# Moving the products of a head's values with its factors behind the last scores and the key sums, in an encoder layer kernel on 8 cores

## The chip, the cores and the metric

The kernel runs on all 8 cores of one Trainium2 chip. Each core computes one half (2048 rows) of one of the 4 sequences; the cores exchange nothing. The metric is the device time in microseconds of the slowest core. Three runs of the kernel before took 2724.0, 2818.24 and 3228.66 us (median 2818.24).

## The reference

One layer, hidden width 2048. `h` is the normed input; `proj = h @ w_in` gives the columns of three branches. Branch A, the one that matters here, is windowed attention with 12 query heads of width 128 on 4 key/value heads:

```
# for each block of 128 queries: keys of the block before, of itself, of the block after
scores = q . k / sqrt(128) + alibi                  # masked to |t - s| <= 128
probs  = softmax([scores, sink_h])[..., :-1]        # the sink's logit is only in the denominator
o_a    = (probs @ v) * silu(z_a)
merged = (o_a @ w_br_a) * g_a + (o_b @ w_br_b) * g_b + (o_c @ w_br_c) * g_c
x      = rmsnorm(x + merged @ w_out)
```

Branch B is a chunked gating unit, branch C attention of 4 heads to 256 memory tokens.

## The kernel before, in words

A core takes its 2048 rows in two halves (`tt` 0 and 1) of 1024. Activations lie transposed in `hT`. Weights come in chunks of 128x2048 through a ring of 8 buffers (`RG`), loaded by GpSimd's queue in the order in which TensorE uses them up; GpSimd waits for TensorE to be done with a chunk before it loads the next into its buffer (line 1302 issues the load).

`steps(tt)` writes out one order of work items. Each engine's program walks this one list and issues, for each item, its own part of it, so every engine executes its parts in the list's order. The part of the list that matters is 19 slots, `i` = 0 to 18. A slot weaves a main list (`slot_main`, projections) with a side list (`slot_side`, attention). `weave` spreads the side items evenly over the main items. In the slots 3 to 12 the side list holds work of three heads at once, and in the second half (slots 3 to 11) it has 15 items over 8 main ones:

- main: `("q", i, s, p)`, the query projection of head i: 8 items of four 512-column matmuls (line 499). ScalarE takes the result out after each half (line 830). In the first half slots 1 to 8 have four more items, which project the memory's keys, and slots 9 and 10 have eight.
- `("sc", i-1, pi)`, pi = 0 to 7: eight packs of scores of head i-1. TensorE multiplies keys and queries into one of two PSUM banks (line 637); ScalarE takes the exponential into one of four buffers `ef_of` (line 861); VectorE multiplies it by the decay into the head's bf16 table (line 1090). ScalarE may fill a buffer only after VectorE's product of four packs earlier.
- `("esum", i-1)`: VectorE adds the three key blocks of each query block in four instructions (lines 1108, 1110, 1115, 1117) into `ES`. The last raises `es_set`.
- `("den", i-2)`: TensorE waits for `es_set` (line 643) and sums `ES` over the keys in four 256-column matmuls (line 645). ScalarE adds the sink (line 872), VectorE takes the reciprocal (line 1122), and SyncE stores it to `row` in HBM (line 1400) and loads it back, broadcast to all partitions, into `GN` (line 1409).
- `("rbz", i-3)`: GpSimd multiplies this factor by the gate silu(z) in place (line 1321), after the row has come in.
- `("pv", i-3, s)`, s = 0, 1: TensorE multiplies the values with the table (line 655), each half into one of three PSUM banks that `den` also uses.
- `("pvm", i-3, s)`: VectorE multiplies this PSUM bank by the factors of `rbz` into `OT` and frees the bank (line 1128). Only VectorE has a part in it. This is the item that is moved.

In the second half a slot runs in this order (M is a main item):

```
M sc0 | M sc1 sc2 | M sc3 den | M rbz pv0 | M sc4 sc5 | M pv1 sc6 | M pvm0 pvm1 | M sc7 esum
```

The list of the next slot follows at once; its `den` is for the head whose `esum` ended this slot, and stands behind three main items and four packs of scores. In slots 13 and 14 the scores and sums are those of branch C (`csc`, `cesum`), four packs, with 16 main items. Each head's `esum` and `pvm` belong to different heads in one slot (i-1 and i-3).

Of the kernel before, what the change touches and what calls it, by code (L numbers as in the profile page):

```python
# [72 lines left out]
def slot_side(i):  # L73

    sc, den, pv = [], [], [[], [], [], []]
    if 1 <= i <= 12:
        sc = [("sc", i - 1, pi) for pi in range(8)]
    elif 13 <= i <= 16:
        sc = [("csc", i - 13, s, mb) for s in range(2) for mb in range(2)]
    if 2 <= i <= 13:  # L80
        den = [("den", i - 2)]
    elif 14 <= i <= 17:
        den = [("cden", i - 14)]
    last = [("esum", i - 1)] if 1 <= i <= 12 else [("cesum", i - 13)] if 13 <= i <= 16 else []
    if 3 <= i <= 14:
        h = i - 3
        pv = [[("rbz", h)], [("pv", h, 0)], [("pv", h, 1)], [("pvm", h, 0), ("pvm", h, 1)]]
    elif i >= 15:
        c = i - 15
        both = [("cpv", c, 0, 0), ("cpv", c, 0, 1), ("cpvm", c, 0, 0), ("cpvm", c, 0, 1),  # L90
                ("cpv", c, 1, 0), ("cpv", c, 1, 1), ("cpvm", c, 1, 0), ("cpvm", c, 1, 1)]
        return sc[:2] + den + sc[2:] + last + both
    q = len(sc) // 4
    return (sc[:2 * q] + den + pv[0] + pv[1] + sc[2 * q:3 * q] + pv[2] + sc[3 * q:4 * q - 1] + pv[3]
            + sc[4 * q - 1:] + last)

# [5 lines left out]
def steps(tt):  # L104
# [65 lines left out]
    for i in range(19):  # L170
        yield from weave(slot_main(tt, i), slot_side(i))
        if i == 14:
            for ch in range(24, 32):
                for s in range(2):
                    yield ("z", ch, s)
# [1390 lines left out]
```

## Time and profile before

| | |
|---|---|
| runs, us | 2724.0, 2818.24, 3228.66 |
| profiled execution, us | 2727.62 |
| its span on the slowest core (core 6), us | 2726.1 |
| spans of the 8 cores, us | 2708.5 to 2726.1 |
| TensorE matmul | 2658.4 us, 98% of the span |
| TensorE weight load | 1248.5 us, 46% |
| VectorE | 841.6 us, 31% |
| ScalarE | 620.5 us, 23% |
| GpSimd | 257.9 us, 9% |
| DMA | mean 105 GB/s |
| chain that ended last | TensorE 93%, VectorE 3%, DMA 2% |

Busy shares are means over the whole span; the slots with attention heads fill about 165 us of each half, from about 280 us and from about 1610 us after the span's start. In the timelines a row gives its start, its duration, the engine (PE is TensorE, DVE is VectorE, ACT is ScalarE, POOL is GpSimd), the line, the operation, `x` how many instructions are merged, and in brackets the idle time before it with what ended it.

### The profile page before, as it was taken

How to read it: one execution, taken by the hardware profiler on the slowest of the kernel's cores; microseconds unless marked ns; L12 is line 12 of the kernel's file. 1: busy time of each engine (PE TensorE's matmuls, PEld its weight loads, DVE VectorE, ACT ScalarE, POOL GpSimd, SP SyncE). 2: the span in 40 equal slices, each digit the busy share in tenths (PEclk: the TensorE clock that was granted, in tenths of full speed). 3: DMA queues.
4: the chain of work that ended last, by engine and by line, in shares of the span. 5: the costliest groups of instructions: out<-in, count | busy, mean ns of one | idle time of the engine just before them, and what ended most of it. 6: DMA issues, size and time to landing. Idle time of an engine off the chain costs nothing.

```text
span 2726.1 us, 34544 instructions; the slowest of 8 cores (2708.5 to 2726.1 us)
## 1 busy us (share of the span) xinstructions
PE 2658.4 (98%) x12593; PEld 1248.5 (46%) x12845; DVE 841.6 (31%) x1450; ACT 620.5 (23%) x1194; POOL 257.9 (9%) x413
## 2 busy tenths in 40 slices
PE   7999999999999999999999998899999999999998
PEld 3444554444444444444444444444444444444443
DVE  6230674133522112222440027704153211211224
ACT  3221443242111111110221134423311111111113
POOL 0001222000000000000001002210000000000000
PEclk9999999999999999999999998999999999999999
DMA  9745777435455554446978443453554454444596
GB/s 213 161 77 96 141 124 129 78 67 92 75 108 108 109 98 76 75 78 127 269 154 155 77 78 78 86 85 63 89 81 71 77 78 76 75 75 76 77 204 152
DMA packets 82164, 286.88 MB, mean 105 GB/s; under 512 B 9168, under 2 KB 9552, under 8 KB 80720
## 3 DMA queue, kind: packets, MB, share of 16 engines
q0 software_dynamic: 55440, 201.74, 46.3%
q1 hardware_dynamic: 26560, 82.91, 10.8%
q8 instruction: 107, 1.75, 0.3%
q14 instruction: 57, 0.47, 0.1%
HBM read 469.44 MB, written 16.91 MB: 178 GB/s over the span
## 4 chain that ended last, share of the span: by engine, by line
PE 93%; DVE 3%; DMA 2%; issue 1%; ACT 0%; POOL 0%; SPq 0%; DVEq 0%; ACTq 0%; POOLq 0%
PE ps L499 89%; PE ps L655 1%; DMA OT<-xs 1%; PE ps L637 1%; PE ps L645 1%; PE ps L684 1%; PE ps L675 1%; DMA RG<-wall 0%; PE ps L707 0%; DVE hT L975 0%; DVE ES L1108 0%; DVE ES L1110 0%; DVE ES L1117 0%; ACT OT L861 0%; DMA row<-IV 0%
## 5 line engine op out<-in xcount | busy, mean ns | idle before, releaser
L499 PE MATMUL ps<-hT,RG 128*128 128x512 bf16 (+1 forms) x7198 | 1638.9, 380 | 12.2 <-ACT AR L892 1.9
L499 PEld LDWEIGHTS ps<-hT,RG 128*128 128x128 bf16 x7360 | 718.9, 98 | 839.4 <-issue 13.7
L499 PE MATMUL ps<-OT,RG 128*128 128x512 bf16 x2009 | 455.8, 379 | 2.1
L1302 POOL DMA_DIRECT2D RG<-wall x376 | 200.3, 536 | 2287.7 <-PE ps L499 2183.0
L1221 DVE TENSOR_TENSOR GN<-ps,GN 128x512 f32<-128x512 f32 x192 | 132.8, 692 | 831.3 <-PE ps L499 812.3
L921 ACT ACTIVATE GN<-ps 128x512 f32<-128x512 f32 x192 | 113.7, 596 | 887.8 <-PE ps L499 887.8
L499 PEld LDWEIGHTS ps<-OT,RG 128*128 128x128 bf16 x2048 | 200.2, 98 | 240.7
L499 PE MATMUL ps<-RG,hT 128*128 128x512 bf16 x986 | 223.2, 380 | 1.2
L499 PE MATMUL ps<-RG,AR 128*128 128x512 bf16 x783 | 172.1, 379 | 1.6 <-DVE AR L1228 0.7
L1090 DVE SCALAR_TENSOR_TENSOR AR<-OT 128x384 bf16<-128x384 f32 (+2 forms) x152 | 79.0, 557 | 262.3 <-ACT OT L861 261.8
L499 PEld LDWEIGHTS ps<-RG,hT 128*128 128x128 bf16 x1008 | 98.9, 98 | 119.5 <-issue 2.0
L803 ACT ACTIVATE OT<-ps 128x512 bf16<-128x512 f32 x128 | 76.4, 597 | 335.3 <-PE ps L499 329.8
L499 PEld LDWEIGHTS ps<-RG,AR 128*128 128x128 bf16 x800 | 78.1, 98 | 95.4 <-issue 1.7
L861 ACT ACTIVATE OT<-ps 128x384 f32<-128x384 f32 (+1 forms) x192 | 90.3, 482 | 92.0 <-PE ps L637 89.1
L939 ACT ACTIVATE HX<-OT 128x512 bf16<-128x512 f32 x64 | 40.3, 630 | 174.4 <-DVE OT L1254 173.5
L1254 DVE TENSOR_TENSOR OT<-ps,OT 128x512 f32<-128x512 f32 x64 | 43.3, 687 | 82.1 <-PE ps L499 49.2
L906 ACT ACTIVATE AR<-ps 128x512 bf16<-128x512 f32 x48 | 28.7, 597 | 137.3 <-PE ps L499 137.2
L1321 POOL TENSOR_TENSOR GN<-GN,OT 128x1024 f32<-128x1024 f32 x24 | 52.8, 2200 | 63.0 <-DMA GN<-row 62.9
L1144 DVE RECIPROCAL IV<-ps 128x256 f32<-128x256 f32 x8 | 14.1, 1758 | 139.6 <-PE ps L645 139.2
L499 PE MATMUL ps<-hT,AR 128*128 128x512 bf16 x250 | 54.9, 379 | 0.3
L1207 DVE SCALAR_TENSOR_TENSOR AR<-ps,SM,CC 128x128 f32<-128x128 f32 x192 | 53.8, 343 | 3.8 <-PE ps L707 3.7
L637 PE MATMUL ps<-AR 128*128 128x384 bf16 (+1 forms) x168 | 50.2, 318 | 0.4
(162 smaller groups left out, 1219.2 us busy)
## 6 DMA issues: line engine op xcount, KB each, us to landing
RG<-wall POOLq DMA_DIRECT2D x376, 512.0 KB, 6.3
GN<-row SPq DMA_DIRECT2D x32, 512.0 KB, 5.1
OT<-xr SPq DMA_DIRECT2D x16, 1024.0 KB, 17.9
y<-OT SPq DMA_DIRECT2D x30, 512.0 KB, 5.9
OT<-xs SPq DMA_DIRECT2D x8, 1024.0 KB, 10.4
HX<-xr SPq DMA_DIRECT2D x16, 512.0 KB, 7.8
OT<-xt SPq DMA_DIRECT2D x16, 512.0 KB, 20.5
hT<-wall POOLq DMA_DIRECT2D x8, 512.0 KB, 13.7
```

The source lines that it names most:

```text
L499: ins = pe.matmul(psb(b, n), lhsT=lhsT, rhs=rhs, start=(i == 0), stop=(i == total - 1))
L637: ins = pe.matmul(psb(b, NJ[j], o), lhsT=kblk(tt, g, j), rhs=qT[:, q0:q0 + NJ[j]], start=True, stop=True)
L803: act.activation(out=ot_slab(ch, s), in_=psb(BANK[nm], 512), func=AF.Silu).then_inc(evict[BANK[nm]], 1)
L861: act.activation(out=ef_of(npk)[:, 0:n], in_=psb(BANK[nm], n), func=AF.Exp, scale=SCALE_A).then_inc(evict[BANK[nm]], 1)
L921: act.activation(out=gate_of(s), in_=psb(BANK[nm], 512), func=AF.Sigmoid).then_inc(evict[BANK[nm]], 1)
L939: act.activation(out=jk, in_=OTF[:, tb, c * 512:(c + 1) * 512], func=AF.Square, accum_out=smc("fq", tb * 4 + c)).then_inc(fq_sq, 1)
L1090: ins = dve.scalar_tensor_tensor(out=Et[:, e0 + o:e0 + o + n], in0=ef_of(npk)[:, o:o + n], scalar=3.0e38, in1=dec_of(h)[:, nd0:nd0 + n], o ...
L1207: dve.scalar_tensor_tensor(out=t1[:, q * 128:(q + 1) * 128], in0=psb(b, 128, q * 128), scalar=smc("lng", g), in1=CC[:, g, :], op0=ALU.mult ...
L1221: dve.tensor_tensor(out=acc if br == 0 else gate, in0=psb(BANK[nm], 512), in1=gate, op=ALU.mult).then_inc(evict[BANK[nm]], 1)
L1254: dve.tensor_tensor(out=x_, in0=psb(BANK[nm], 512), in1=x_, op=ALU.add).then_inc(evict[BANK[nm]], 1)
L1302: pool.dma_start(out=RG[:, n % NSLOT, :], in_=wall[row * 128:(row + 1) * 128, :]).then_inc(landed[n % NSLOT], 16)
L1321: pool.tensor_tensor(out=rb_of(h), in0=rb_of(h), in1=OT[:, h * 1024:(h + 1) * 1024], op=ALU.mult).then_inc(rbz_set, 1)
```

## The change

Only the order of the side list in slots 3 to 14 changes. The two `pvm` items stood between the last but one and the last pack of scores; they now stand at the end, behind the last pack and the sum:

```diff
     q = len(sc) // 4
-    return (sc[:2 * q] + den + pv[0] + pv[1] + sc[2 * q:3 * q] + pv[2] + sc[3 * q:4 * q - 1] + pv[3]
-            + sc[4 * q - 1:] + last)
+    return (sc[:2 * q] + den + pv[0] + pv[1] + sc[2 * q:3 * q] + pv[2] + sc[3 * q:] + last + pv[3])
```

Here `pv[3]` is `[("pvm", h, 0), ("pvm", h, 1)]`, and `last` is `[("esum", i - 1)]` or `[("cesum", i - 13)]`. The number of items stays the same, so `weave` moves the last pack and the sum to earlier main items. A slot of the second half becomes:

```
M sc0 | M sc1 sc2 | M sc3 den | M rbz pv0 | M sc4 sc5 | M pv1 sc6 | M sc7 esum | M pvm0 pvm1
```

In the first half the end of a slot with 12 main items was `sc6 M pvm0 M pvm1 M sc7 esum` and is `sc6 M sc7 M esum M pvm0 pvm1`. No instruction, buffer, wait or transfer is added or removed, and the order in which weight chunks are used stays.

## Rows read from the trace of the kernel before

**Rows 1.** Spans and mean granted TensorE clock of cores 3 and 7.
```profile
core 3: 2709.3 us, clock 0.995
...
core 7: 2725.0 us, clock 0.992
```

**Rows 2.** TensorE's waits on core 6: line, waited for: us in total, times, longest.
```profile
PE ps L645 <- DVE ES L1117: 24.8, 13, 2.8
```

**Rows 3.** The same wait on core 7, then on core 3.
```profile
PE ps L645 <- DVE ES L1117: 20.1, 10, 2.4
...
PE ps L645 <- DVE ES L1117: 12.6, 10, 2.4
```

**Rows 4.** Timeline, TensorE, core 6: start, us, what, [idle before it, releaser].
```profile
1670.70 0.60 PE L645 MATMUL ps<-ES,BLK 128*128 128x256 bf16 x4 [2.26 <-DVE ES L1117]
...
1675.36 0.33 PE L637 MATMUL ps<-AR 128*128 128x384 bf16 x1
...
1677.25 0.27 PE L637 MATMUL ps<-AR 128*128 128x256 bf16 x1
...
1683.00 0.60 PE L645 MATMUL ps<-ES,BLK 128*128 128x256 bf16 x4 [2.18 <-DVE ES L1117]
```

**Rows 5.** Timeline, ScalarE, core 6, the same slot.
```profile
1675.78 0.49 ACT L861 ACTIVATE OT<-ps 128x384 f32<-128x384 f32 x1 [0.97 <-PE ps L637]
...
1678.00 0.48 ACT L861 ACTIVATE OT<-ps 128x384 f32<-128x384 f32 x1
```

**Rows 6.** Timeline, VectorE, core 6, the same slot.
```profile
1672.41 1.74 DVE L1122 RECIPROCAL IV<-IV 128x256 f32<-128x256 f32 x1
...
1676.85 1.28 DVE L1128 TENSOR_TENSOR OT<-ps,GN 128x512 bf16<-128x512 f32 x2
1678.59 0.63 DVE L1090 SCALAR_TENSOR_TENSOR OT<-OT 128x256 bf16<-128x256 f32 x2 [0.46 <-ACT OT L861]
1679.32 0.63 DVE L1108 TENSOR_TENSOR ES<-OT 128x896 bf16<-128x896 bf16 x1
...
1680.18 2.54 DVE L1115 TENSOR_TENSOR ES<-ES,OT 128x896 bf16<-128x896 bf16 x1
1682.64 0.21 DVE L1117 TENSOR_TENSOR ES<-ES,OT 128x128 bf16<-128x128 bf16 x1
```

**Rows 7.** Timeline, GpSimd, core 6, the same slot.
```profile
1680.12 2.11 POOL L1321 TENSOR_TENSOR GN<-GN,OT 128x1024 f32<-128x1024 f32 x1 [1.58 <-DMA GN<-row]
```

**Rows 8.** Timeline, TensorE, core 3, a slot of the second half.
```profile
1677.67 0.60 PE L645 MATMUL ps<-ES,BLK 128*128 128x256 bf16 x4 [0.28 <-DVE ES L1117]
...
1688.07 0.60 PE L645 MATMUL ps<-ES,BLK 128*128 128x256 bf16 x4 [0.27 <-DVE ES L1117]
```

**Rows 9.** Timeline, VectorE and GpSimd, core 3, the same slot.
```profile
1677.44 3.95 DVE L1090 SCALAR_TENSOR_TENSOR AR<-OT 128x128 bf16<-128x128 f32 x5
...
1677.62 2.42 POOL L1321 TENSOR_TENSOR GN<-GN,OT 128x1024 f32<-128x1024 f32 x1 [2.50 <-DMA GN<-row]
...
1681.32 1.74 DVE L1122 RECIPROCAL IV<-IV 128x256 f32<-128x256 f32 x1
...
1690.13 2.12 POOL L1321 TENSOR_TENSOR GN<-GN,OT 128x1024 f32<-128x1024 f32 x1 [4.61 <-DMA GN<-row]
```

**Rows 10.** Stretches: us, busy time of each engine, granted clock, DMA; core 7, then core 3.
```profile
1600.00:1800.00 200.00, 181.41 (x924) 90.59 (x925) 126.86 (x207) 81.02 (x166) 37.95 (x31) 0.94 0.43 83
...
1667.30:1708.80 41.50, 40.45 (x232) 21.25 (x232) 37.59 (x69) 21.90 (x48) 9.25 (x7) 1.00 0.41 87
```

**Rows 11.** Timeline, GpSimd's product beside VectorE: core 2, then core 0.
```profile
1713.54 2.36 POOL L1321 TENSOR_TENSOR GN<-GN,OT 128x1024 f32<-128x1024 f32 x1 [3.96 <-DMA GN<-row]
...
1713.83 1.74 DVE L1122 RECIPROCAL IV<-IV 128x256 f32<-128x256 f32 x1
...
308.37 1.27 DVE L1128 TENSOR_TENSOR OT<-ps,GN 128x512 bf16<-128x512 f32 x2
...
309.16 2.13 POOL L1321 TENSOR_TENSOR GN<-GN,OT 128x1024 f32<-128x1024 f32 x1 [0.52 <-DMA GN<-row]
```
## The prediction

> **What bounds the kernel now.** TensorE is busy nearly all the span, so I read first what it waits for. On core 6 one wait stands out: the matmuls of `den` (line 645) wait for the last instruction of `esum` (line 1117), 24.8 us in 13 waits [rows 2]; on core 7 it is 20.1 us in 10, on core 3 12.6 us in 10 [rows 3]. Core 3's span is 15.7 us shorter than core 7's [rows 1]: the core that waits least is among the fastest.
>
> Then the timeline of one slot of the second half, core 6. `den` starts at 1670.70, the next `den` at 1683.00 after 2.18 us of idleness [rows 4], so TensorE was there at 1680.82: a slot is 10.12 us of TensorE work. The other engines show why it waited. The matmul of sc7 starts at 1677.25 [rows 4], its exponential at 1678.00 [rows 5], its product on VectorE at 1678.59, and `esum` at 1679.32; the third instruction of `esum` takes 2.54 us where the first, of the same size, takes 0.63 [rows 6]. It starts at 1680.18, 0.06 us after GpSimd's `rbz` product of 2.11 us started at 1680.12 [rows 7], and ends just behind it. So GpSimd's product holds VectorE up by 1.91 us, inside `esum`, and TensorE pays for it.
>
> Core 3 has the same slot with GpSimd's product elsewhere. There it starts at 1677.62, behind `esum`, and holds the next head's products up (five in 3.95 us) [rows 9]; `den` then waits 0.27 to 0.28 us, and the slot lasts 1688.07 - 1677.67 = 10.40 us [rows 8].
>
> The wait has a second price. On core 7 the granted clock is 0.94 of full between 1600 and 1800 us [rows 10], so 12% of that stretch, 24 us, ran at 1.2 GHz in place of 2.4 GHz, and work there took twice as long: 12.0 us lost, 0.6 us for each us waited (12.0 / 20.1). On core 3 a stretch of four such slots with waits of 0.27 us has a clock of 1.00 [rows 8, 10]. I take it that this loss goes with the long waits.
>
> **The change, part by part.** *sc7 moves one main item earlier on TensorE.* From the start of sc6, 1675.36, to that of sc7, 1677.25, are 1.89 us [rows 4]: sc6 itself and two main items, 0.86 us each. With one between, sc7 starts at 1676.39. TensorE's own work stays the same. Its PSUM bank is that of sc5, evicted before sc6's exponential at 1675.78 [rows 5]: no new wait.
>
> *On ScalarE* the exponential of sc6 started 0.42 us behind its matmul, that of sc7 0.75 us [rows 4, 5], since the query eviction stands ahead of it. Now sc7's comes first: 1676.39 + 0.42 = 1676.81. The query eviction moves behind it by at most one exponential (0.48 us); the next head's scores need it three and more main items later, and that covers it.
>
> *On VectorE* sc7's product followed 0.59 us behind the start of its exponential (1678.00, 1678.59) [rows 5, 6]: now 1677.40. VectorE is free, as the `pvm` pair, which held it from 1676.85 for 1.28 us [rows 6], has gone. `esum` starts 0.73 us later, 1678.13, and its last instruction starts 2.54 - 0.63 = 1.91 us less than 3.32 us after the first (1679.32 to 1682.64) [rows 6], 1.41 us: 1679.54. `den` can start 0.36 us behind it (1682.64, 1683.00) [rows 4, 6]: 1679.90. TensorE comes at 1680.82, so 0.92 us are to spare where 2.18 us were waited. With GpSimd's product still inside the sum, 0.99 us of wait would remain.
>
> *Where does GpSimd's product fall?* It waits for the row: reciprocal, store, load. On core 6 the reciprocal ends at 1674.15 and GpSimd starts at 1680.12, 5.97 us later [rows 6, 7]; on core 3 it is 1683.06 to 1690.13, 7.07 us [rows 9]. The reciprocal stands behind the four first packs' products; now the `pvm` pair (1.2 us start to start) stands ahead of these too. From `esum`'s last instruction to the reciprocal's end it was 3.8 us (on core 6 the sum before ended with a start at 1670.34, by 0.36 us ahead of 1670.70), and becomes 5.0. So GpSimd starts 11.0 to 12.1 us behind one `esum`, and the next one's last instruction starts one period, 10.1 us, behind it: the product lands 0.9 to 2.0 us behind `esum`, on the tail of the `pvm` pair and on the products of sc0 to sc3. SyncE's load also waits for the `pvm` of the head two before; that pair ends 1.4 us behind an `esum`, the row needs it 5 us behind it or later.
>
> What a hold-up of VectorE there costs: VectorE's own work in a slot is the 12.30 us period less 1.91 held up and less its idle time. On core 3, with 1.93 us of hold-up in the products (3.95 against 2.02), the slot was 10.40 us and the wait 0.27 [rows 8, 9], with sc7 still late. I take 0.27 us as what is left at each of 9 slots of the second half, 2.4 us. The bounds: 0 (the 0.92 us to spare take it all) and 0.6 us (VectorE without any idleness: 8.8 us of work, by my sum over this slot, and 1.91 us held up against 10.12), 0 to 5.4 us.
>
> On this hold-up the page "SBUF — State Buffer" of the Trainium skill (Practical consequences, among the port rules) says that a VectorE instruction with two SBUF inputs contends with a GpSimd instruction that reads SBUF, one with at most one SBUF input outside the two-port modes does not. The traces agree as far as they go: a reciprocal (one input) that starts 0.29 us into a GpSimd product takes its usual 1.74 us; a `pvm` pair (PSUM and one SBUF input) during which one starts takes 1.27 us [rows 11]. By it the `pvm` pair runs through beside GpSimd: my sum of 2697 us stays, and the second rival below, 2742 us, falls away.
>
> *The pvm pair* moves about 3.3 us later. It frees the banks of pv0 and pv1, next wanted by the next slot's pv0, 0.36 + 0.43 (`den`, 1024 columns) + 0.86 = 1.65 us behind the start of `esum`'s last instruction. The first `pvm` starts 0.14 us behind that and takes 0.64: hidden by 0.9 us.
>
> *First half.* Slots there are 1.5 us or more longer, and core 6 waited 4 of its 13 times; the same shift of sc7 covers them. *Slots 13 and 14* have 16 main items a slot, and VectorE is mostly idle: nothing.
>
> **The sum, core 7**: 2725.0 - 20.1 - 12.0 + 2.4 = 2695.3 us. Core 3, by the same 0.6: 2709.3 - 12.6 - 7.5 + 2.4 = 2691.6. Core 7 stays the slowest. Around the span lie 2727.62 - 2726.1 = 1.5 us: **2697 us**, 1.1% under the profiled execution, 2727.6. That execution agrees with the fastest of the three runs (2724.0) and is 3% under their median (2818.24), which is no base for a sum out of this trace.
>
> **The rivals.**
> *The hold-up stays inside the sum.* If the row comes sooner than I think (GpSimd within 4.2 us of the reciprocal's end, 9.2 us behind the sum before), or VectorE is late for another reason, each of ten waits is 1.0 us: 10 us and 6 us for the clock, 2725.0 - 32.1 + 16 + 1.5 = 2710 us. Against: no latency in the rows is under 5.97. Chance 0.14.
>
> *The wait moves to the banks of pv0, and the kernel is slower than before.* If GpSimd's product starts at or just ahead of the first `pvm` and holds it for 2.11 us, the bank is free 0.14 + 2.11 + 0.64 = 2.9 us behind the sum's last start, against 1.65: 1.25 us of wait in each of 24 slots, 30 us, and 18 us at the lower clock: 2725.0 - 32.1 + 48 + 1.5 = 2742 us. It decides from where GpSimd starts within 0.2 us of `esum`'s end, and only if `pvm` can be held up. Against: the estimate of 0.9 to 2.0 us, and rows 11. Chance 0.07.
>
> *The wait does not belong to the order*, or another wait of the same length (a late transfer) takes its place: 2725 us. Chance 0.06.
>
> *More than I see*: no wait left and other slots shorter, 2688 to 2692 us. Chance 0.05.
>
> **How the numbers follow.** The forecast has 0.68, with its own range of 2692 to 2703 (the bounds 0 and 5.4 us, and 3.6 us that equal executions differ by, 2724.0 against 2727.6). To leave out 2 in 10 the range must hold the first rival: 2688 to 2723. 2% is about what a measurement of this kernel can tell from no change. Faster by it would need 2673 us, below every case, as even all the waits for `esum` with their clock are 32 us on core 7: 0.04 for what I don't see. Slower by it needs 2782 us, above the second rival's 2742: 0.03. Within it: 0.93.
>
> **What would show each step.** TensorE's wait at line 645 falls from 10 to 25 us a core to under 5; the granted clock between 1600 and 1800 us rises to 0.99 or 1.00; the eight-item slots last 10.1 to 10.4 us from `den` to `den` on all cores; the `pvm` pair follows line 1117 at once; GpSimd's product starts behind line 1117 and holds line 1090 up, not lines 1108 to 1117; the spans of the cores draw together. Wrong would be a wait at line 655 (banks), waits at line 637 (ScalarE behind a full `ef_of`), or a long instruction in lines 1108 to 1117 in most slots.

## The result and the profile after

The kernel after takes 2696.47 us (median of 13 runs), the kernel before 2730.67 us (median of 13, run beside it). 2697 us was forecast. Some executions, of every kernel here, ran with a lower TensorE clock on the cores of one die or of both and took longer (up to 3237 us): all times and ratios from here on are without them, but for three milder ones (2719.6 us of the kernel after, 2749.9 and 2757.2 us of the kernel before beside experiment 8), which count in the ratios and nowhere else. So read, the medians are 2695.6 and 2724.3 us, and the ratio is 0.990, 95% interval 0.9875 to 0.9924: 1.0% faster.

The profiled execution took 2692.73 us, its span 2691.2 us on the slowest core. First the spans and the mean granted TensorE clock of the two cores of [rows 1]:

```profile
core 3: 2689.1 us, clock 0.997
...
core 7: 2691.2 us, clock 0.996
```

All eight cores now lie between 2687.2 and 2691.2 us, where they lay 17.6 us apart. TensorE's longest waits on core 7 (us in total, times, longest) are those at the start of the program:

```profile
PE ps L519 <- DVE GN L1011: 6.5, 2, 5.5
PE ps L540 <- DVE AR L990: 5.0, 1, 5.0
```

Of the wait for the sum of [rows 3], 20.1 us on this core, 0.3 us is left (the change took a line out, so line 645 is now 644, and so on by one). On the other cores it is 0.3 to 1.6 us; core 6, which waited 24.8 us [rows 2], has 1.5 us:

```profile
PE ps L644 <- DVE ES L1116: 1.5, 2, 1.2
```

Nearly all of it is one wait, of 1.22 us at 312.19, in the first slot with a `pvm`. There GpSimd's product still falls into the sum, whose third instruction, of 768 columns, takes 2.34 us (0.56 us on core 7, where it is not hit):

```profile
309.36 2.13 POOL L1320 TENSOR_TENSOR GN<-GN,OT 128x1024 f32<-128x1024 f32 x1 [1.11 <-DMA GN<-row]
...
309.56 2.34 DVE L1114 TENSOR_TENSOR ES<-ES,OT 128x768 bf16<-128x768 bf16 x1
```

Cores 0, 2 and 4 have the same hit in the same slot, with waits of 1.29, 1.21 and 0.78 us.

The stretch of [rows 10] on core 7 (us, busy time of PE, weight load, DVE, ACT, POOL, granted clock, DMA share, GB/s): TensorE is busy 199.6 of 200 us, where it was 181.4, and the clock is at its full 2.4 GHz, where its mean was 0.94 of that.

```profile
1600.00:1800.00 200.00, 199.59 (x1065) 100.29 (x1064) 116.80 (x207) 89.34 (x176) 38.98 (x35) 1.00 0.48 95
```

The timeline of one slot of core 7 shows how, from one sum to the next:

```profile
1674.69 0.21 DVE L1116 TENSOR_TENSOR ES<-ES,AR 128x128 bf16<-128x128 bf16 x1
1674.82 1.28 DVE L1127 TENSOR_TENSOR OT<-ps,GN 128x512 bf16<-128x512 f32 x2
...
1675.63 0.60 PE L644 MATMUL ps<-ES,BLK 128*128 128x256 bf16 x4
...
1677.93 2.12 POOL L1320 TENSOR_TENSOR GN<-GN,OT 128x1024 f32<-128x1024 f32 x1 [4.32 <-DMA GN<-row]
1677.96 1.74 DVE L1121 RECIPROCAL IV<-IV 128x256 f32<-128x256 f32 x1
...
1681.32 0.27 PE L636 MATMUL ps<-AR 128*128 128x256 bf16 x1
...
1681.74 0.49 ACT L860 ACTIVATE OT<-ps 128x384 f32<-128x384 f32 x1 [0.54 <-PE ps L636]
1682.33 0.63 DVE L1089 SCALAR_TENSOR_TENSOR AR<-OT 128x256 bf16<-128x256 f32 x2 [0.47 <-ACT OT L860]
...
1683.06 0.62 DVE L1107 TENSOR_TENSOR ES<-AR 128x896 bf16<-128x896 bf16 x1
...
1683.61 0.22 DVE L1109 TENSOR_TENSOR ES<-AR 128x128 bf16<-128x128 bf16 x1
...
1683.93 0.62 DVE L1114 TENSOR_TENSOR ES<-ES,AR 128x896 bf16<-128x896 bf16 x1
...
1684.47 0.22 DVE L1116 TENSOR_TENSOR ES<-ES,AR 128x128 bf16<-128x128 bf16 x1
...
1684.61 1.28 DVE L1127 TENSOR_TENSOR OT<-ps,GN 128x512 bf16<-128x512 f32 x2
...
1685.72 0.60 PE L644 MATMUL ps<-ES,BLK 128*128 128x256 bf16 x4
1685.80 2.55 DVE L1089 SCALAR_TENSOR_TENSOR OT<-OT 128x128 bf16<-128x128 f32 x2
...
1685.94 2.13 POOL L1320 TENSOR_TENSOR GN<-GN,OT 128x1024 f32<-128x1024 f32 x1 [2.30 <-DVE OT L1127]
```

Read it from the second `den`, at 1685.72. sc7's matmul starts at 1681.32, its exponential at 1681.74 (0.42 us later, as forecast, where it was 0.75), its product at 1682.33, the sum at 1683.06, its last instruction at 1684.47, 1.41 us later. No instruction of the sum takes over 0.63 us. GpSimd's product starts at 1677.93 in this slot, 3.24 us behind the sum's last instruction at 1674.69, beside a reciprocal that takes its usual 1.74 us, and in the next slot at 1685.94, 1.47 us behind 1684.47, where it holds a product of line 1089 up (two in 2.55 us). The `pvm` pair (line 1127) follows the sum at once.

On core 6 the distance from `den` to `den` is 10.00 us in eight slots running; two of the starts:

```profile
1642.01 0.60 PE L644 MATMUL ps<-ES,BLK 128*128 128x256 bf16 x4
...
1652.01 0.60 PE L644 MATMUL ps<-ES,BLK 128*128 128x256 bf16 x4
```

### The profile page after: what moved, and what is told of

It reads as the page before. It is cut to its first block, busy times and chain, and to the rows that moved or that the text cites. A ratio compares the mean times of both kernels' runs of the same rounds, so it can differ in the third digit from the quotient of the medians.

```text
span 2691.2 us, 34796 instructions; the slowest of 8 cores (2687.2 to 2691.2 us)
## 1 busy us (share of the span) xinstructions
PE 2659.9 (99%) x12845; PEld 1244.4 (46%) x12845; DVE 829.9 (31%) x1450; ACT 622.8 (23%) x1194; POOL 257.7 (10%) x413
## 4 chain that ended last, share of the span: by engine, by line
PE 97%; DMA 1%; DVE 1%; issue 0%; ACT 0%; SPq 0%; POOL 0%; DVEq 0%; ACTq 0%; POOLq 0%
PE ps L498 92%; PE ps L636 1%; PE ps L654 1%; DMA OT<-xs 1%; PE ps L644 1%; PE ps L683 1%; PE ps L674 1%; DMA RG<-wall 1%; PE ps L706 0%; DVE hT L974 0%; DVE HX L980 0%; DVE GN L980 0%; DVE hT L969 0%; DVE AR L990 0%; DVE AR L987 0%
## 5 line engine op out<-in xcount | busy, mean ns | idle before, releaser
L1143 DVE RECIPROCAL IV<-ps 128x256 f32<-128x256 f32 x8 | 14.1, 1758 | 145.0 <-PE ps L644 144.5
## 6 DMA issues: line engine op xcount, KB each, us to landing
hT<-wall POOLq DMA_DIRECT2D x8, 512.0 KB, 14.2
```

## The experiments

**1. Only VectorE's order.** The step list is that of the kernel before; VectorE alone walks it with the `pvm` items put behind the slot's sum.

```diff
+        def pvm_last(tt):          # VectorE's list: holds ("pvm", ...) back until behind esum / cesum
...
-                for step in steps(tt):
+                for step in pvm_last(tt):
```

> The kernel before, with only VectorE's own order changed: it does the pvm pair behind the sum of its slot; the last pack of scores keeps its late place on TensorE and ScalarE. Theory (what the change does is to take GpSimd's product off the sum, by putting the sum ahead of the pvm pair and the reciprocal later): the chain from the last pack to den is as late as in the slots of core 3 without a hold-up, so den waits 0.27 us in about 9 slots of the second half, the granted clock stays at 1.00, eight-item slots last 10.4 us, and the time is 2697 to 2701 us. Rival (the gain is the earlier place of the last pack on TensorE): the waits at line 645 stay at 10 to 25 us a core, 2720 to 2728 us.

Measured: ratio to the kernel before 0.9923 (0.9907 to 0.994), runs of 2703.6, 2705.4 and 2709.0 us. The waits on line 645 are 4.2 to 7.0 us a core. So the bulk of the gain, about 20 of 29 us, comes with VectorE's order alone, and the rival falls. But the expectation of 2697 to 2701 us was missed too, and so was that of the clock: four of the cores have 0.99 between 1600 and 1800 us, not 1.00. On core 5:

```profile
PE ps L645 <- DVE ES L1129: 6.9, 9, 2.7
```

```profile
1649.37 0.60 PE L645 MATMUL ps<-ES,BLK 128*128 128x256 bf16 x4 [0.27 <-DVE ES L1129]
...
1662.21 1.01 PE L645 MATMUL ps<-ES,BLK 128*128 128x256 bf16 x4 [2.72 <-DVE ES L1129]
...
1675.89 0.60 PE L645 MATMUL ps<-ES,BLK 128*128 128x256 bf16 x4 [2.20 <-DVE ES L1129]
...
1686.28 0.60 PE L645 MATMUL ps<-ES,BLK 128*128 128x256 bf16 x4 [0.27 <-DVE ES L1129]
```

Most slots wait 0.27 us, as expected, but two wait 2.72 and 2.20 us. The slot that ends at 1662.21 shows why, on VectorE and GpSimd:

```profile
1657.26 1.15 DVE L1102 SCALAR_TENSOR_TENSOR AR<-OT 128x256 bf16<-128x256 f32 x2 [1.66 <-ACT OT L861]
...
1659.80 2.18 POOL L1333 TENSOR_TENSOR GN<-GN,OT 128x1024 f32<-128x1024 f32 x1 [1.33 <-DMA GN<-row]
1659.92 2.14 DVE L1129 TENSOR_TENSOR ES<-ES,AR 128x128 bf16<-128x128 bf16 x1
```

GpSimd's product starts at 1659.80 and holds the sum's last instruction, at 1659.92, for 2.14 us. With the last pack still late, sum and product come close enough that it is sometimes hit.

**2. Only the earlier last pack.** The list of the kernel after with the `pvm` pair ahead of the sum.

```diff
-    ... sc[3 * q:] + last + pv[3])
+    ... sc[3 * q:] + pv[3] + last)
```

> The kernel after, with the pvm pair ahead of the sum again: sc7, pvm0, pvm1, esum. The last pack is as early on TensorE as in the change. Theory: VectorE does sc7 at 1677.40 in place of 1678.59 and the pvm pair (1.20 us) behind it, so the sum starts at 1679.33, where it started before (1679.32), and GpSimd's product still falls on it: waits at line 645 of 12 to 25 us a core, the clock under 1.00 between 1600 and 1800 us, 2715 to 2728 us. Rival (the earlier place of the last pack is what gains): 2695 to 2702 us.

Measured: 0.9963 (0.995 to 0.9977), median 2716.3 us, within what was expected. The waits for the sum are 5.9 to 18.5 us a core, three cores of eight below the 12 us expected. The largest, on core 4:

```profile
PE ps L644 <- DVE ES L1116: 18.5, 10, 2.5
```

TensorE's earlier scores alone bring about a third of the gain: VectorE spends the time they give it on the `pvm` pair, and the sum starts nearly when it did (on core 3 8.44 us behind a `den`, where it was 8.62). The parts measured alone, 0.8% and 0.4%, add up to roughly the whole, within their intervals.

**3. GpSimd's product made short, in the old order.** The kernel leaves the gate out for 1008 of the 1024 columns.

```diff
-                        pool.tensor_tensor(out=rb_of(h), in0=rb_of(h), in1=OT[:, h * 1024:(h + 1) * 1024],
+                        pool.tensor_tensor(out=rb_of(h)[:, 0:16], in0=rb_of(h)[:, 0:16], in1=OT[:, h * 1024:h * 1024 + 16],
```

> The kernel before, with GpSimd's product done over 16 of the 1024 columns only (the gate of branch A is left out for the rest), so that it is short. Theory (the wait is GpSimd's product holding VectorE up inside or ahead of the sum): no instruction of the sum over 0.7 us, waits at line 645 of at most 0.3 us in 9 slots, clock 1.00, 2695 to 2700 us, with the old order. Rival (VectorE's own order is too late even without GpSimd): waits of over 1 us stay in most slots, 2712 us or more.

Measured: two runs of 2694.9 and 2696.6 us. Every core waits 2.4 to 2.6 us in 9 waits, none over 0.3 us, and the clock is 1.00. Core 7's waits, then core 6's stretch:

```profile
PE ps L645 <- DVE ES L1117: 2.6, 9, 0.3
```

```profile
1600.00:1800.00 200.00, 197.31 (x1053) 98.86 (x1051) 106.87 (x207) 87.00 (x175) 16.39 (x35) 1.00 0.46 94
```

This shows the cause by itself, on two runs: with nothing moved, taking GpSimd's 2.1 us product away removes all of the long waits and all of the lost clock. The waits of 2.2 us before were its hold-up of VectorE, not a lack of time on VectorE.

**4. The product put back into the sum, in the new order.** GpSimd's product waits for the last pack's product of its slot, so that it starts with the sum.

```diff
+                        pool.wait_ge(decayed, 96 * tt + 8 * min(h + 3, 12))
                         pool.tensor_tensor(out=rb_of(h), ...
```

> The kernel after, with one wait more on GpSimd: its product for the head of a slot starts only when VectorE has done the last pack's product of that slot, so it runs together with the sum. It puts the hold-up back into the sum and leaves the new order as it is. Theory: the sum is held up by about 1.9 us in each slot; in the second half 0.9 us of that is spare, so den waits about 1.0 us in 8 or 9 slots there, 9 us and up to 6 us for the clock; first half little or nothing: 2702 to 2712 us. Rival (the new order gains wherever the product falls): 2694 to 2699 us.

Measured: 0.9911 (0.9891 to 0.9931), runs of 2701.8 and 2703.6 us; all cores wait 8.7 or 8.8 us, about 1.0 us in each of 8 slots (core 7), with a clock of 1.00 (core 5's stretch):

```profile
1659.55 0.60 PE L644 MATMUL ps<-ES,BLK 128*128 128x256 bf16 x4 [1.02 <-DVE ES L1116]
...
1670.69 0.60 PE L644 MATMUL ps<-ES,BLK 128*128 128x256 bf16 x4 [1.02 <-DVE ES L1116]
```

```profile
1600.00:1800.00 200.00, 191.11 (x1023) 96.07 (x1022) 127.08 (x207) 87.55 (x173) 41.48 (x34) 1.00 0.43 90
```

The first rival's price of 1.0 us a slot was right (0.99 by its working, 1.02 measured), so the 0.92 us to spare are real: the same hold-up inside the sum costs half of what it did. Its price for the clock, 6 us in ten waits, was wrong: waits of 1.0 us cost the clock nothing.

**5. The short product, in the new order.** The edit of experiment 3 on the kernel after.

> The kernel after, with GpSimd's product done over 16 of 1024 columns only (the gate of branch A is left out for the rest). It shows what the hold-up still costs in the new order. Theory (in the new order it falls on VectorE's spare time): 10.00 us slots and no waits as in the kernel after, spans within 2 us of its spans, 2693 to 2697 us. Rival (the hold-up still costs something behind the sum, in waits other than that for the sum): 2685 to 2691 us.

Measured: 0.9876 (0.9848 to 0.9905), runs of 2692.4 to 2693.3 us, spans 2686.3 to 2690.9 us against 2687.2 to 2691.2. Each core keeps one wait of 0.3 us:

```profile
PE ps L644 <- DVE ES L1116: 0.3, 1, 0.3
```

So GpSimd's product costs at most 1 to 3 us more in the new order, which is not clear of the spread between executions (the kernel after took 2692.3 to 2697.8 us).

**6. The new order in the second half only.**

```diff
+    tail = sc[3 * q:] + last + pv[3] if tt == 1 else sc[3 * q:4 * q - 1] + pv[3] + sc[4 * q - 1:] + last
```

> The new order in the second half only, the old one in the first. Theory (each half's gain is its own waits, and those of the first half were 0.8 to 6.2 us a core with little loss of clock): the second half has 10.00 us slots; the slowest core keeps 6 to 8 us of the first half: 2699 to 2705 us. Rival (the first half's order sets the phase in which the second half runs, or the first half gains as much): outside 2697 to 2707 us.

Measured: two runs of 2698.7 and 2701.0 us, at the lower edge of what was expected. The waits left, nearly all in the first half, are 3.3 to 8.9 us a core, most on core 5:

```profile
PE ps L645 <- DVE ES L1117: 8.9, 6, 2.8
```

So the second half gives about 25 of the 29 us. Two runs don't fix the first half's part better than 2 to 5 us.

**7 and 8. Longer waits, and the clock.** Experiment 4 again, with one more GpSimd operation ahead of the product (times 1, from `ONEF`), over 512 and over 896 columns. The sum is held up longer; the order stays.

```diff
+                        pool.tensor_tensor(out=rb_of(h)[:, 0:512], in0=rb_of(h)[:, 0:512],
+                                           in1=ONEF[:, 0:1].broadcast_to([128, 512]), op=ALU.mult).then_inc(pool_own, 1)
+                        pool.wait_ge(pool_own, 12 * tt + h + 1)
```

> The kernel with GpSimd's product put into the sum, as in the run before, and ahead of it a second GpSimd operation over 512 columns (times 1), 1.1 us longer in all. The waits for the sum should be about 2.1 us in 8 slots of the second half, as long as they were in the kernel before, and about 1 us in 5 slots of the first half. In the run with the single product the waits were 1.0 us, the clock lost nothing in the attention slots, and the time was 2702 us. Theory (waits of about 2.2 us bring stretches at 1.2 GHz behind them, waits of 1.0 us don't): 2702 + 9 + 5 for the waits and 8 to 12 us for the clock, 2722 to 2730 us, granted clock 0.94 to 0.97 between 1600 and 1800 us. Rival (the stretches at 1.2 GHz had another cause than these waits): clock 0.99 or 1.00 there, 2712 to 2718 us.

Measured with 512 columns: 0.9961 (0.9941 to 0.998), median 2715.2 us. The waits are 1.87 us in the second half (2.1 expected), in slots of 11.99 us, and the clock stays at 1.00 (core 5):

```profile
1656.92 0.60 PE L644 MATMUL ps<-ES,BLK 128*128 128x256 bf16 x4 [1.86 <-DVE ES L1116]
...
1668.91 0.60 PE L644 MATMUL ps<-ES,BLK 128*128 128x256 bf16 x4 [1.87 <-DVE ES L1116]
```

```profile
1600.00:1800.00 200.00, 183.77 (x990) 92.74 (x988) 134.27 (x207) 86.29 (x171) 52.77 (x44) 1.00 0.43 90
```

```profile
PE ps L644 <- DVE ES L1116: 20.2, 14, 1.9
```

The waits add up to 20.2 us, as much as core 7's 20.1 us before [rows 3], and cost no clock, against my expectation; the time is the rival's, 2712 to 2718 us. So what the clock loses does not follow the sum of the waits. That left open whether the length of the waits had to do with it at all, so:

> As the run with the second GpSimd operation over 512 columns, with 896 columns, so that each wait for the sum is about 0.8 us longer: 2.6 us in 8 slots of the second half, 1.8 us in 5 of the first. With 512 columns the waits were 1.87 us, in slots of 11.99 us, the clock was 1.00, and the time was 2715.7 us. Theory (waits must be longer than 1.87 us in such slots for the clock to fall, and those of 2.2 us in the kernel before were): granted clock 0.93 to 0.96 between 1600 and 1800 us; 2715.7 + 10 for the waits and 8 to 14 us for the clock, 2733 to 2740 us. Rival (the clock fell for another reason than the length of the waits): clock 0.99 or 1.00, 2724 to 2728 us.

Measured with 896 columns: 1.0021 (0.9984 to 1.0058), median 2735.9 us. As expected of the theory: the waits are 2.50 us, and the clock falls (core 6):

```profile
1649.93 0.62 PE L644 MATMUL ps<-ES,BLK 128*128 128x256 bf16 x4 [2.56 <-DVE ES L1116]
...
1664.23 1.01 PE L644 MATMUL ps<-ES,BLK 128*128 128x256 bf16 x4 [2.51 <-DVE ES L1116]
...
1678.41 0.60 PE L644 MATMUL ps<-ES,BLK 128*128 128x256 bf16 x4 [2.50 <-DVE ES L1116]
...
1691.03 0.76 PE L644 MATMUL ps<-ES,BLK 128*128 128x256 bf16 x4 [2.50 <-DVE ES L1116]
...
1705.33 1.01 PE L644 MATMUL ps<-ES,BLK 128*128 128x256 bf16 x4 [2.50 <-DVE ES L1116]
```

```profile
1600.00:1800.00 200.00, 176.30 (x895) 88.54 (x911) 140.31 (x204) 81.53 (x164) 59.90 (x43) 0.95 0.39 80
```

After the waits that end at 1649.93, 1664.23 and 1691.03 the slots last 14.3, 14.2 and 14.3 us, after that at 1678.41 12.6 us: a fall of the clock costs its slot 1.7 us. A mean clock of 0.95 over 200 us is 20 us at 1.2 GHz, 10 us lost, close to the 9 us or so by which the time exceeds what the waits alone would give (2715.2 + 11.2 more us of waits = 2726); core 6 also waits once, for 1.9 us, for a weight chunk, perhaps because GpSimd, which issues these loads, is kept longer. So the same kernel with waits of 1.87 us keeps 2.4 GHz and with 2.50 us doesn't.

Two things stay open. The wait and its slot grow together (11.99 and 12.62 us), so these runs don't tell the length of a wait from its share of the slot. And waits of about 2 us went both ways. In the kernel before, core 5, a slot of 12.12 us and a slot of 14.06 us, with a mean clock of 0.88, both followed a wait of 2.00 us:

```profile
1636.35 0.60 PE L645 MATMUL ps<-ES,BLK 128*128 128x256 bf16 x4 [2.00 <-DVE ES L1117]
...
1648.47 0.60 PE L645 MATMUL ps<-ES,BLK 128*128 128x256 bf16 x4 [2.00 <-DVE ES L1117]
...
1662.53 0.60 PE L645 MATMUL ps<-ES,BLK 128*128 128x256 bf16 x4 [2.26 <-DVE ES L1117]
```

In experiment 2, core 5, six waits of 1.82 to 2.02 us in a row left the clock at 1.00; one of them:

```profile
1697.18 0.60 PE L644 MATMUL ps<-ES,BLK 128*128 128x256 bf16 x4 [2.01 <-DVE ES L1116]
```

Those of 2.18 to 2.26 us in the kernel before were followed by a slow slot in many cases, but not in all: from 1670.70 to 1683.00 [rows 4] the slot is 12.30 us.

## Why the prediction was right, and where it was not

*What bounds the kernel*: right. TensorE's wait for the sum was what could be gained, and the long waits came from GpSimd's product holding VectorE up. Experiment 3 shows it.

*The chain from sc7 to the sum*: right to the hundredth. Forecast from the rows: exponential 0.42 us behind the matmul, product 0.59, sum 0.73, its last instruction 1.41 us later; the trace after has 0.42, 0.59, 0.73 and 1.41. The time to spare, 0.92 us, shows in experiment 4.

*Where GpSimd's product falls*: right in kind, short in size. 0.9 to 2.0 us behind the sum's last instruction was forecast; in the stretch from 1640 to 1712 us, the 58 products of the eight cores start 0.4 to 4.5 us behind it. I had left out that a hold-up of the first packs delays the reciprocal, and so the next row; core 7's two slots above, 3.24 and 1.47 us, take turns in that way. None of the 58 falls into the sum; the one hit that is left, on four cores, is in the first half, which the prediction took as covered by the same shift. Experiment 1 shows that this needs both parts of the change: with the sum 0.86 us and more later it is hit now and then.

*What is left of the wait*: wrong in size. 0.27 us at 9 slots, 2.4 us, was taken from core 3's slots, where the last pack was still late. Measured: nothing at eight of the nine on core 6, and 0.28 us at the first, whose sum the change does not touch. The lower bound, 0, was the truth for these eight, and the reason was in the prediction: 0.92 us to spare. The upper bound, 0.6 us a slot, rests on 8.8 us of VectorE's own work; the trace of before has VectorE busy for 10.45 us between 1670.70 and 1683.00 on core 6, less 1.91 us held up 8.5 us, and the bound would have been 0.3 us.

*A slot's length*: 10.12 us of TensorE work was forecast from a slot with a wait, 10.00 us measured without one. A wait lengthens a slot by 0.12 us more than the profile counts: 10.39 us with 0.27 us in experiment 1, 11.14 with 1.02 in experiment 4, 11.99 with 1.87 in experiment 7, 12.30 with 2.18 before [rows 4], against 10.00. Core 7's slots have no wait either and are 10.03 and 10.09 us in turn; what the 0.03 and 0.09 us are is open.

*The clock*: the size was right on core 7 (12.0 us forecast; its mean clock rose from 0.992 to 0.996, and from 0.94 to 1.00 in the stretch), but the rule behind it, 0.6 us for each us waited, was not. The loss comes fall by fall, 1.7 us each: core 7 had seven slots with one (13.8 to 14.2 us), which is the 12 us. Whether the clock falls depends on how long the waits are, or on their share of the slot: never at 1.0 and at 1.87 us (experiments 4 and 7), in some slots at 2.0 to 2.3 us (the kernel before), in most at 2.50 us (experiment 8). For the forecast this made no difference, since all the long waits went; the rivals' times were priced too high by it.

*The sum*: core 7's span was forecast at 2695.3 us and is 2691.2; 2.1 us of the 4.1 are the waits that did not stay (0.3 us for 2.4), and about 1 us is the 0.12 us that each of the ten waits cost beyond its count; the rest is open. The median of all 13 runs, 2696.5, lies 3.8 us above the profiled execution, so that it met the 2697 by luck better than the working deserves.

*The rivals.* Of the fourth, "more than I see", the mechanism came true in part: no long wait left in the second half and slots of 10.0 us where 10.12 and 0.27 of wait were counted on; the profiled execution, 2692.7 us, lies at the lower end of the forecast's own range (2692 to 2703) and next to the rival's (2688 to 2692). The first, the hold-up inside the sum, is what experiment 4 made; the third falls, as the wait went with the order and no other took its place. The second, on the slower side, that GpSimd's product holds a `pvm` and TensorE waits for its bank, had its chance on core 0: the product starts at 1630.40, 0.11 us behind the start of the sum's last instruction, the `pvm` pair 0.03 us later.

```profile
1630.29 0.22 DVE L1116 TENSOR_TENSOR ES<-ES,OT 128x128 bf16<-128x128 bf16 x1
...
1630.40 2.12 POOL L1320 TENSOR_TENSOR GN<-GN,OT 128x1024 f32<-128x1024 f32 x1 [0.99 <-DMA GN<-row]
...
1630.43 1.28 DVE L1127 TENSOR_TENSOR OT<-ps,GN 128x512 bf16<-128x512 f32 x2
...
1631.62 2.79 DVE L1089 SCALAR_TENSOR_TENSOR AR<-OT 128x128 bf16<-128x128 f32 x5
```

The pair takes 1.28 us, as ever, while the products behind it are held (five in 2.79 us). So the coincidence happens, and costs nothing. This is what the page "SBUF — State Buffer" of the Trainium skill (Practical consequences) says: a VectorE instruction with at most one SBUF input, outside the two-port modes, does not contend with GpSimd. The prediction could only argue it from rows in which the product came second [rows 11]; here it came first.

## What to carry to other kernels

When TensorE waits for a short VectorE instruction that took four times its usual length, look for a GpSimd tensor operation that starts just ahead of it: the cure is to move what is on the critical path away from it, and to leave beside it work that it doesn't hold (here PSUM times one SBUF input, and a reciprocal). Put the instruction that another engine waits for ahead of those that nobody waits for, and check that what these free (here a PSUM bank, forecast to be wanted 1.65 us later) is not wanted sooner. A wait can have a second price in TensorE's clock (here 12.0 us on top of 20.1), and it need not follow the sum of the waits: find it from the granted clock of the stretch.

## What the runs showed of the hardware that I had not expected

TensorE kept 2.4 GHz through eight waits of 1.87 us in slots of 11.99 us, and lost it in part with waits of 2.50 us around the same work, in slots that are 12.6 us without a loss and 14.1 to 14.3 us with one; at 2.00 us it did both (the kernel before, core 5). VectorE instructions with two SBUF inputs and a GpSimd product hold each other up in both directions: the product that started 0.18 us into a VectorE instruction took 2.42 us where 2.12 is usual [rows 9], while a `pvm` pair started 0.03 us into a product ran at its full speed.
